# A feed-forward's down product as one Strassen product at the end, its operands kept in DRAM

### What does this kernel compute?

```python
D_MODEL, D_FF = 1024, 2816

def rms_norm(x, g):
    y = x * lax.rsqrt(jnp.mean(x * x, axis=-1, keepdims=True) + RMS_EPS)
    return y * g

def swiglu(x, w_gate, w_up, w_down):
    return (jax.nn.silu(x @ w_gate) * (x @ w_up)) @ w_down

h = x + 0.5 * rms_norm(swiglu(rms_norm(x, ff1_pre_g), w_gate, w_up, w_down), ff1_post_g)
mix, rows = token_mixer(rms_norm(h, mix_pre_g), ...)
```

### What was edited?

The down product leaves the chunks. The hidden values of two neighbouring chunks (a pair) and the two halves of the tokens form the four blocks B11 to B22; their four Strassen sums are made by VectorE (`t_adds`) and all seven blocks are stored to DRAM (`kept_b`). GpSimd makes the four sums of the down weights (`down_sums`), which are stored too (`kept_a`). When all chunks are done, seven stages of 11 steps follow: a step loads one block of each operand (256 KB each) into rings of 8 and 6, splits both, and does 12 matmuls, that accumulate in four banks over the 11 pairs of a stage. Two of the stages go on in the banks of an earlier one. The copies and additions into `y`, the squares, the residual and the high and low parts of the first tile are put between the steps. Sums of squares are added up on VectorE or GpSimd ahead of TensorE, so that there is one for the first tile's norm where there were three, three for the second's where there were four, and six (one and five) for the norm of the residual where there were nine. The order of products in a chunk changes, and chunks alternate between two sets of four banks. `sb_keep` becomes one column for each of the first blocks of slots.

```diff
-PROGRAM = ["A12", "A11", "A22", 0, "S1", "S2", 1, "S4", "S3", 2, 3]
-FIRST_PROGRAM = ["A11", "A12", "S1", "S2", "S4", "S3", "A22", 0, 1, 2, 3]
+PROGRAM = ["A11", "A12", "S1", "S2", "A22", "S4", "S3"]
+FIRST_PROGRAM = ["A11", "A12", "S1", "S2", "S4", "S3", "A22"]
...
+STAGES = [("A11", "B11"), ("A12", "B21"), ("S2", "T2"), ("A22", "T4"), ("S3", "T3"), ("S1", "T1"), ("S4", "B22")]
+STAGE_BANK = [4, 0, 4, 0, 4, 0, 4]
+ONTO = [False, False, True, False, True, False, False]
+RING_A, RING_B = 8, 6
+POOL_FROM = 5 * KPAIRS
...
+def chunk_bank(c, bank):
+    return bank - 4 * (c % 2)
...
+    kept_a = nc.dram_tensor("kept_a", [KPAIRS, P, len(KEPT_A) * TT], F32, kind="Internal").ap()
+    kept_b = nc.dram_tensor("kept_b", [KPAIRS, P, len(KEPT_B) * TT], F32, kind="Internal").ap()
...
+            def load_b(n):
+                s, k = n // KPAIRS, n % KPAIRS
+                if n >= RING_B:
+                    sp.wait_ge(step_done, n - RING_B + 1)
+                else:
+                    sp.wait_ge(product_done, product_n(HIDDEN - 1, ("S2", "A22", "S3")[n // 2]))
...
+                sp.dma_start(b_places(n)[0], kept_b[k, :, j * TT:(j + 1) * TT]).then_inc(b_in[n % RING_B], 16)
...
-            def down_slice(c, i):
-                n, d = down_n(c, i), 4 * (c % 2) + i
...
-                for j in range(2):
-                    of = 2 * (c // 2 - 1) + j
-                    for t in range(NT):
-                        last = split3(pe, bank_pairs[d % 2][:, t, :], wdh[:, i // 2, j, i % 2, :], wdl[:, i // 2, j, i % 2, :],
-                                      h_hi(of, t), h_lo(of, t), start=j == 0, stop=j == 1)
...
+            def step(s, k):
+                n = KPAIRS * s + k
...
+                pe.wait_ge(b_low, n + 1)
+                _, a_lo, a_hi = a_places(n)
+                _, b_lo, b_hi = b_places(n)
+                for d in range(KH):
+                    c = slice(d * P, (d + 1) * P)
+                    last = split3(pe, ps[:, STAGE_BANK[s] + d, :], a_hi[:, c], a_lo[:, c], b_hi, b_lo,
+                                  start=k == 0 and not ONTO[s], stop=k == KPAIRS - 1)
+                last.then_inc(step_done, 1)
...
+            for s in range(len(STAGES)):
+                for k in range(KPAIRS):
+                    step(s, k)
+                    if (s, k) == (5, 4):
+                        out_square_sum()
+            first_second_sum()
             first_values(0)
...
+            def t_adds(pair):
+                even, odd = 2 * pair, 2 * pair + 1
+                b11, b12 = h_part(even, "g0"), h_part(even, "g1")
+                b21, b22 = h_part(odd, "g0"), h_part(odd, "g1")
+                dve.wait_ge(h_done, NT * (odd + 1))
...
+                dve.tensor_tensor(sums_t[:, 2, :], b22, b12, ALU.subtract).then_inc(t_made, 1)
+                dve.tensor_tensor(sums_t[:, 0, :], b12, b11, ALU.subtract).then_inc(t_made, 1)
...
+            def down_stage():
+                for n in range(RING_B, STEPS_1):
+                    b_lo(n)
+                    if n + 2 < POOL_FROM:
+                        a_lo(n + 2)
+                    if n == 27:
+                        for d in range(KH):
+                            add_y(1, d, 0, 0, 0)
...
+                    elif n == 60:
+                        for d in range(KH):
+                            add_y(4, d, KH, 0, 3 * KH)
+                    elif n == 61:
+                        for k in range(KH, KC):
+                            add_square(0, k)
+                    elif n == 72:
+                        for d in range(KH):
+                            add_y(5, d, KH, 1, 3 * KH)
+                        for d in range(KH):
+                            add_y(5, d, 0, 1, KH)
+                    if 67 <= n < 67 + KC:
+                        resid_made(0, n - 67)
+                    if 68 <= n < 68 + KC:
+                        low(0, n - 68)
...
+            for n in range(POOL_FROM, STEPS_1 + 2):
+                if n < STEPS_1:
+                    a_lo(n)
+                if 67 < n - 2 - 1 < 67 + KC:
+                    second_add(n - 2 - 1 - 67)
```

More of the change, by code:

```diff
@@ L255 @@
 LATE += [("D", p) for p in range(HIDDEN)]
-LANDED_BEFORE = [32 + 16 * KC] * NT + [32] * (KC - NT) + _landed + [0] * (LATE_RING - KC - RING)
+RING_LOADS = [[16 * len(range(s, STEPS_1, ring)) for s in range(ring)] for ring in (RING_A, RING_B)]
+LANDED_BEFORE = [32 + 16 * KC] * NT + [32 + n for n in RING_LOADS[1]] + _landed + RING_LOADS[0]
 LATE_N = {p: n for n, p in enumerate(LATE)}
@@ L263 @@
 DOWN_BANKS = [0, 1, 4, 5, 6, 7, 2, 3]
[L266 to L306, removed]
+UNITS_2 = [(0, 1), (2, 3), (4, 5), (6,), (7,)]
+SUMS_AFTER = {3: [0], 5: [1], 7: [2, 3, 4]}
 def build_program(nc):
@@ L835, in _ @@
-            sp.dma_start(keep[:], sb_keep_d).then_inc(const_in, 16)
-            sp.dma_start(kadd[:], past_k[0, :, :]).then_inc(kadd_in, 16)
-            sp.dma_start(flat(vadd), past_v[0, :, :]).then_inc(vadd_in, 16)
-            sp.dma_start(masks[:].rearrange("p a b c -> p (a b c)"), sb_masks_d).then_inc(masks_in, 16)
+            load_a11(2)
+            load_a21(2)
+            load_second("A12", 2)
+            load_second("A22", 2)
+            load_down(0)
+            for c in range(FIRST, HIDDEN):
+                n = c + 1
+                if n < HIDDEN:
+                    load_second("A22", n)
+                    load_second("A12", n)
+                    load_a11(n)
+                    load_a21(n)
+                if c == FIRST:
+                    keep_hidden(0)
+                keep_hidden(c - 1)
+                if n == HIDDEN:
+                    for m in range(6):
+                        load_a(m)
+                    for m in range(4):
+                        load_b(m)
+                if c == FIRST or c % 2:
+                    pair = 0 if c == FIRST else c // 2
+                    keep_sums(pair)
+                    if pair + 1 < KPAIRS:
+                        load_down(pair + 1)
@@ new lines, in out_square_sum, with late_square_sums @@
+            def out_square_sum():
+                pe.wait_ge(out_sum, KC - 1)
+                pe.wait_ge(copied, COPIES + 4 * KH)
+                pe.matmul(ps[:, 4, :], ones[:], square_place(0, 0), start=True, stop=True).then_inc(out_sums, 1)
+            def late_square_sums():
+                pe.wait_ge(out_sum, KC - 1 + KH - 1)
+                pe.wait_ge(combined, SUMS + 5 * KH)
+                pe.matmul(ps[:, KC - 1, :], ones[:], late_square(KH), start=True, stop=False)
+                for q in range(2):
+                    pe.wait_ge(out_sum, KC - 1 + KH - 1 + q + 1)
+                    last = pe.matmul(ps[:, KC - 1, :], ones[:], late_square(2 * q), start=False, stop=q == 1)
+                last.then_inc(out_sums, 1)
@@ L1444, in copy_out @@
                 act.wait_ge(product_done, product_n(c, op))
-                act.activation(h_part(c, part), ps[:, PRODUCT[op][0], :], ACT.Copy).then_inc(copied, 1)
+                if c >= H_RING and part == "g0":
+                    pair = (c - H_RING) // 2
+                    act.wait_ge(t_made, 4 * (pair + 1))
+                    act.wait_ge(b2_kept if c % 2 else b1_kept, 16 * (pair + 1))
+                act.activation(h_part(c, part), ps[:, chunk_bank(c, PRODUCT[op][0]), :], ACT.Copy).then_inc(copied, 1)
@@ new lines, in high @@
+            def high(t, k):
+                act.wait_ge(r_ready, KC * t + k + 1)
+                act.activation(xh[:, k, tile(t)], resid[:, k, tile(t)], ACT.Copy,
+                               scale=gains[:, KC * G_MIX_PRE + k:KC * G_MIX_PRE + k + 1]).then_inc(xh_ready, 1)
+                if t == 0:
+                    if k >= KH:
+                        act.wait_ge(second_sum, k - 3)
+                    out = square_place(0, k)
+                else:
+                    if k >= 4:
+                        act.wait_ge(sums, 2 + (k - 4) // 2)
+                    out = second_square(k)
+                act.activation(out, resid[:, k, tile(t)], ACT.Square).then_inc(sq_ready, 1)
@@ L1524, in chunk @@
+                op_high(n, "A22")
+                op_high(n, "S4")
                 gate_silu(c, 1)
                 copy_out(c, "u0")
-                if more:
-                    down_high(n, 0)
-                    op_high(n, "S4")
-                else:
-                    last_down_high(0)
-                    last_down_high(1)
-                for t in range(NT):
-                    hidden_hi(c, t)
-                if more:
-                    op_high(n, "S3")
+                op_high(n, "S3")
@@ new lines, in last_chunk @@
+            def last_chunk():
+                c = HIDDEN - 1
+                copy_out(c, "g0")
+                gate_silu(c, 0)
+                a_hi(0)
+                a_hi(1)
+                copy_out(c, "u1")
+                a_hi(2)
+                a_hi(3)
+                copy_out(c, "g1")
+                a_hi(4)
+                a_hi(5)
+                b_hi(0)
+                b_hi(1)
```

(152 more changed lines are left out.)

620 lines of the change are left out of this document (302 added, 318 removed).

### What does the profiler show before the change?

The page is one execution under the profiler, slowest core; times in us unless marked ns, Lnnn a source line. Parts: engine busy times, 40 slices in busy tenths (PEclk is TensorE's granted clock), DMA queues, the critical chain, the costliest instruction groups (busy, mean ns, idle before and its releaser), DMA issues. The chain is left out here.

```text
span 1143.2 us, 15562 instructions; the slowest of 8 cores (1139.7 to 1143.2 us)
## 1 busy us (share of the span) xinstructions
PE 1109.5 (97%) x6128; PEld 958.3 (84%) x6128; DVE 654.3 (57%) x962; ACT 418.1 (37%) x746; POOL 244.2 (21%) x174
## 2 busy tenths in 40 slices
PE   6999999999999999999999999899999999999996
PEld 5788888888888888888888776798999888989996
DVE  6976666666666666666666489556646344342202
ACT  6953333333333333333333255445544332330001
POOL 0343222233222233222233000201232311000001
PEclk9999999999999999999999999999999999999998
DMA  9602222221221221122111352411310310999930
GB/s 271 174 28 56 56 56 56 52 51 56 56 56 56 56 56 55 47 56 51 48 47 50 73 158 71 118 54 47 99 45 27 109 45 3 299 323 336 302 114 19
DMA packets 48536, 106.53 MB, mean 93 GB/s; under 512 B 5712, under 2 KB 18512, under 8 KB 48336
## 3 DMA queue, kind: packets, MB, share of 16 engines
q1 hardware_dynamic: 48464, 105.54, 31.3%
HBM read 103.39 MB, written 2.13 MB: 92 GB/s over the span
## 5 line engine op out<-in xcount | busy, mean ns | idle before, releaser
L886 PE MATMUL ps<-operands_a,op_hi 128*128 128x512 f32 x352 | 137.9, 392 | 8.0 <-DVE operands_a L1899 8.0
L1870 DVE TENSOR_TENSOR op_lo<-op_sum,op_hi 128x512 fp32r<-128x512 f32 x118 | 91.3, 787 | 94.8 <-POOL op_sum L2492 92.5
L887 PE MATMUL ps<-operands_a,op_hi 128*128 128x512 f32 x352 | 137.5, 391 | 0.0
L888 PE MATMUL ps<-operands_a,op_lo 128*128 128x512 f32 x352 | 137.4, 390 | 0.0
L886 PE MATMUL ps<-hidden_r,wdh 128*128 128x512 f32 x320 | 124.6, 389 | 0.0
L887 PE MATMUL ps<-hidden_r,wdh 128*128 128x512 f32 x320 | 124.5, 389 | 0.0
L888 PE MATMUL ps<-hidden_r,wdl 128*128 128x512 f32 x320 | 124.5, 389 | 0.0
L2498 POOL TENSOR_TENSOR hidden<-hidden,rstd 128x512 f32<-128x512 f32 x44 | 68.1, 1550 | 250.8 <-ACT hidden L1490 250.8
L2017 DVE TENSOR_TENSOR y<-ps,y 128x1024 f32<-128x1024 f32 x72 | 87.7, 1218 | 53.8 <-PE ps L888 53.8
L1445 ACT ACTIVATE hidden<-ps 128x512 f32<-128x512 f32 x80 | 47.9, 599 | 161.1 <-PE ps L888 159.8
L886 PE MATMUL ps<-operands_b,op_hi 128*128 128x512 f32 x240 | 93.4, 389 | 0.0
(11 more groups left out here) (279 smaller groups left out, 2185.7 us busy)
## 6 DMA issues: line engine op xcount, KB each, us to landing
w<-wg SPq DMA_DIRECT2D x22, 512.0 KB, 11.0
w<-wu SPq DMA_DIRECT2D x22, 512.0 KB, 11.5
w<-wd SPq DMA_DIRECT2D x22, 512.0 KB, 5.2
wd_raw<-wd SPq DMA_DIRECT2D x80, 128.0 KB, 2.3
a_raw<-wg SPq DMA_DIRECT2D x22, 256.0 KB, 4.1
a_raw<-wu SPq DMA_DIRECT2D x22, 256.0 KB, 5.1
op_sum<-wg SPq DMA_DIRECT2D x20, 256.0 KB, 4.3
op_sum<-wu SPq DMA_DIRECT2D x20, 256.0 KB, 2.6
```

What stands on the lines that cost most here:

```text
L886: pe.matmul(out, wa, xa, start=start, stop=False, skip_group_check=True)
L887: pe.matmul(out, wa, xb, start=False, stop=False, skip_group_check=True)
L888: return pe.matmul(out, wb, xa, start=False, stop=stop, skip_group_check=True)
L1870: dve.tensor_tensor(op_lo[:, op_slot(op), :, :], op_fp32(c, op), op_hi[:, op_slot(op), :, :].bitcast(F32), ALU.subtract).then_inc(op_ready, 1)
```

### How long did it take before?

| what | us |
|---|---|
| median of 3 runs | 1145.84 (1144.52 to 1146.44) |
| span of the profiled execution, slowest core | 1143.2 (cores 1139.7 to 1143.2) |
| TensorE busy | 1109.5 (97%) |
| VectorE busy | 654.3 (57%) |
| ScalarE busy | 418.1 (37%) |
| GpSimd busy | 244.2 (21%) |
| DMA, mean over the span | 93 GB/s (HBM read 103.39 MB, written 2.13 MB) |

### What was predicted before the run?

The prediction took TensorE, never idle from 300 to 400 us, to bound the kernel where the change acts. From 1145.8 us it took 37 us of savings and added 4 us, giving 1113 us, range 1105 to 1124.

### Faster or slower?

Change in run time: +3.5%.

| | kernel before | changed kernel |
|---|---|---|
| median of the executions, us | 1146.14 (1144.52 to 1146.75, 4) | 1185.03 (1183.39 to 1189.05, 4) |
| ratio, 95% interval | | 1.035 (1.033 to 1.037) |
| span of the profiled execution, us | 1143.2 (cores 1139.7 to 1143.2) | 1184.6 (cores 1167.1 to 1184.6) |
| TensorE busy, us | 1109.5 | 1113.3 |
| TensorE idle, us | 33.7 | 71.3 |

The change made the kernel 39 us slower. In two later measurements some cores had a lower granted clock under the kernel before as well; there only the cores at full clock are compared, and no ratio is given.

What follows compares the result with a forecast made beforehand.

Steps and rivals of the forecast that it cites:

- 132 matmuls at 0.226 us, 29.8 us: Down product: 1,056 matmuls become 924 in seven Strassen products of 11 steps with 12 matmuls, saving 29.8 us.
- sums of squares and the idle time between the halves, 5 and 2 us: Sums over all partitions drop from 16 to 10, 5 us; most of TensorE's 2.7 us idle at 680 to 700 goes.
- Both fit: Down-stage steps: ACT copies 1.25 and VectorE subtractions 1.6 us against TensorE's 2.7; load asks 190 GB/s, 336 was seen.
- I allow 4 us for both: 4 us for VectorE falling behind at interleaved residual work and chunk 3 losing the down slices that covered its operand preparation.
- the chunks with VectorE needing 13 of 19 us: Chunks shrink to 84 matmuls, 19 us on TensorE, with VectorE needing about 13.
- too much work for VectorE: Steps 67 to 75, interleaved residual work: added operations put VectorE some 6 us behind, mostly covered by the ring.
- The strongest way to slower: Operand ring, one queue: a step only every 3.25 us, 77 steps cost 41 us more, 1154 us; slower overall 0.05.

### Why was the prediction wrong?

The prediction was 1113 us, 33 us faster; the measured time was 1185 us against 1146, 39 us slower. The main cause of the outcome is that TensorE, which did not wait in the chunks before, waits in them for ScalarE: ScalarE works in order and stands at a high part whose weights come late from the one DMA queue, with a copy behind it that TensorE needs. Moving two high parts behind that copy (and the low part that follows them behind a sum on VectorE) gave 1151.7 us, 1.006 (1.004 to 1.008) of the kernel before, where the changed kernel stood at 1.035. On cores at full clock, where the changed kernel is 31 us slower than the kernel before, this one edit is worth about 24 us.

**What goes: 132 matmuls at 0.226 us, 29.8 us.** Right. TensorE has 144 instructions fewer, and at full clock the pace was the same (440 or 441 matmuls in 100 us of the down stage, 443 in 100 us before). With the high parts moved and GpSimd's sums and low parts taken away from beside VectorE, TensorE was busy 1086.7 us on the profiled core, 1109.5 before, although its mean clock was 0.982 against 0.994.

**What goes: sums of squares and the idle time between the halves, 5 and 2 us.** Right in size. From the first values of the mixer to the transposes that end this part the kernel before took 51.5 us, the changed one 43.1 or 43.2, on every core.

**"Both fit": each step's loads, copies and subtractions against 2.7 us on TensorE.** Right for the steps without residual work: from 600 to 650 us, say, TensorE never idled. At the entry it did not hold. The queue stood at the store of the last sums until 507.5 us, the next operand behind it was issued at 507.9 and took 7.0 us to land, and TensorE idled 4.2 us. From 480 to 540 us the DMA engines of that core were busy 77% of the time at 249 GB/s, so the order of the queue, and not their rate alone, made this wait.

**"I allow 4 us for both", the chunks with VectorE needing 13 of 19 us, and the last stage.** This step failed. It named two of the four places below, chunk 3 and the last stage, and allowed 4 us for both, where TensorE waited 8.2 and 14 us; the copies, which cost most, it put at nothing. It compared how long each engine works with how long TensorE works, and took what fits to cost nothing. The busy times did fit: from 100 to 480 us VectorE was busy 65% of the time, GpSimd 54% and ScalarE 35%. But the engines and the queue work in order, and an operation that must wait holds all that stand behind it. Four waits came of that:

- the copies behind the late weights, 17.0 us on the profiled core, 11.8 to 28.3 by core. The queue itself stood at a store that waited for GpSimd's weight sums, 71.8 us in six waits from 200 to 480 us, with those weights behind it;
- chunk 3's first operand, 8.2 us: GpSimd's new sums ran beside VectorE's preparation and stretched an operation from 0.6 to 1.7 us. Moved out of the way, the stall reappeared one chunk later (1180.7 us, nothing won), since a store of those sums then held the next weights in the queue; with the queue reordered as well it moved one chunk more, to 6.6 to 9.0 us;
- the last stage, 14 us: of the two explanations, too much work for VectorE (the prediction's, with 6 us) and a round trip of 5.9 us a step between ScalarE and VectorE, the second bears most. Letting ScalarE take a slice one step later, with the same work, cut TensorE's wait from 13.9 to 5.0 us on one core; there a step takes 4.9 us with VectorE hardly idle, so what stays is work, slowed by GpSimd beside it;
- the entry to the down stage, 4.2 us.

**The clock was not in the sum at all.** The prediction counted all stalls as idle time only. The profiled core's clock went from 0.994 to 0.953; (1 - 0.953) x 1184.6 less (1 - 0.994) x 1143.2 is 49 us of full speed lost, part of it in idle time. Busy time shows what was paid: 35 us of work left, and it rose by 4. Behind the 8.2 us wait the clock fell to half (1.2 GHz) for about 5 us, was full for about 4 and then stood at 0.81, between the two levels of 1.2 and 2.4 GHz, up to about 245 us on four of the eight cores. The Trainium skill, "TensorE: Matmul & The Clock Gate", Part 1, knows two levels with idling as the reason for the lower, and this case's trace agrees as to the fall behind a stall. For the stretch at 0.81 the Trainium skill, same page and part, tells of a peak-current limiter at 13/16 for a whole die once three of its cores run dense matmuls. The level agrees; the extent does not, as cores 0, 1, 4 and 5 had the stretch and 2, 3, 6 and 7 did not, nor does the occasion, as the kernel before kept 0.994 to 0.997 on all eight. That stretch is not settled as a consequence of the stall: on the full-clock cores of another chip the unedited kernel had the stall and no stretch, and was 31 us slower than before, not 39. So about 8 us of the measured loss go with it, and the rest with stalls and the short falls behind them. At the slower pace TensorE also waited less: the copies held up the four cores with the stretch for 11.8 to 17.0 us, the other four for 21.2 to 28.3.

**The strongest way to slower was the wrong one.** It named the operand ring fed too slowly, 3.25 us in each of 77 steps. The ring kept up for most of the stage: it left TensorE idle for 4.2 us at the entry and 13.8 in the last stage on the profiled core. More was lost in the chunks that the change had made shorter, 25 us of waits on that core, 37 on another, and the falls of the clock behind them.

With the high parts moved, GpSimd's work taken from beside VectorE and the queue reordered, the slowest of four full-clock cores took 1144.4 us, the kernel before 1145.1. With ScalarE's slice one step later as well, one core reached the transposes behind this part of the program 8 us ahead of the kernel before (at 725.0 us against 733.1), with 21.5 us of idle time of TensorE still in it. Both together are 30 us, an estimate of what the smaller number of matmuls and sums is worth when all stalls are gone; no kernel reached it, so it is argued, not shown.

### What carries over to other kernels?

When work is taken from the engine that is always busy, the work that stays on the others must be checked for order, not only for sum: for each operation that waits on a load or on another engine, ask what stands behind it on its engine or queue and when that is needed. A load or a store that waits belongs behind everything that is needed sooner, and where two engines hand a slice to and fro, one step of lag takes the round trip out. And a stall of TensorE is to be priced with the matmuls behind it at the lower clock, which in this kernel cost about as much as the idle time.

### What did the runs show of the hardware?

A VectorE operation with two SBUF inputs (128 x 512 fp32) took 0.6 to 0.7 us alone and 1.7 beside a GpSimd operation, the low part of four slices 2.48 or 6.85 us; an addition from PSUM took 0.6 in both cases. The Trainium skill, "SBUF — State Buffer", section "Who interferes with whom", has a VectorE instruction with two SBUF inputs contend with a GpSimd instruction that reads SBUF, because its second input comes through the read interface that the two share. The trace agrees: the operations with two SBUF inputs grew and the addition from PSUM did not, and the excess of 1.0 to 1.1 us is less than one GpSimd operation of 1.3 to 1.7 us.

In the chunks of the changed kernel the granted clock fell to half (matmuls 0.43 us apart, for 3 to 5 us) behind waits of 4.4 and 2.5 us on the profiled core and, on core 7, behind waits down to 2.0 us; behind other waits of these two cores, of 1.1 to 3.2 us, it did not. The mean from 300 to 400 us was 0.95 on the profiled core, with 5.6 us idle, and 1.00 once most of these waits were gone. On cores 0, 1, 4 and 5 of one chip the clock stood at 0.81 for some 160 us behind a stall, while core 6, with the same stall, had means of 0.93 to 1.00 in the same time.
